# Two resident token halves with sublayers alternating between them, interleaved mixers and 1024-column vector operations

## The chip, the cores and the metric

The kernel runs on all 8 cores of one Trainium2 chip. Each core holds its own tokens and exchanges nothing with the others; weights are read by every core. A core has five engines with queues of their own, each executed in order: TensorE (PE, with weight loads shown as PEld), VectorE (DVE), ScalarE (ACT), GpSimd (POOL) and SyncE (SP, which only issues DMAs here). The metric is the device time in microseconds of the slowest core; lower is better.

## The reference, cut to what matters

Per core there are two halves of 1024 tokens and 1024 channels: half 0 is four context sequences of 256 tokens, half 1 one latent grid of 1024 tokens that also attends to 512 cached keys. Both halves pass the same two layers:

```python
def modulate(x, shift, scale): return x * (1 + scale) + shift
def post_norm_residual(x, out, gate, g, b): return layer_norm(ALPHA * x + gate * out, g, b)

# layer 0, mixer: 1280 projected columns = 512 Fourier, 512 q, 128 k, 128 v
f, q, k, v = split(h @ w_in)
out = concat([real(fft2(f)) in groups of 64, attention(rope(rms(q)), rope(rms(k)), v)]) @ w_out
# layer 1, mixer
bg, cg, xin = split(h @ w_in, 3);  out = (bg * conv3(cg * xin)) @ w_out
# both layers, FFN with D_FF = 2816
a, g = split(conv3(h @ w_up), 2);  out = (silu(g) * a) @ w_down
```

So there are four sublayers for each half: mixer, FFN, mixer, FFN, each ending in a layer norm over the channels, and the next sublayer reads all channels of the normed result. `w_ada` (24 blocks of 512 columns) times the condition vector gives shifts, scales and gates for both halves.

## The kernel before

Activations lie with channels on the partitions and tokens along the free axis: `xT` is 8 chunks of 128 channels by 1024 tokens in f32 (the residual), `actA` the bf16 input of a sublayer, `actT` the 22 chunks inside the FFN. Only one half is resident. `for h in range(2)` runs all four sublayers for half 0 and then loads `x` again and runs them for half 1; the FFN's buffers and the mixer's share one region (`RR`), handed over from stage to stage.

A small recording layer (`Sched`, `MM`, `ACT`, `TT`, `STT`) fixes every engine's order as the code is written, and puts waits on semaphores where tiles depend on each other. So the order of the Python statements is the order on each engine, and an instruction that waits holds up all that stands behind it on its engine. The rows below name helper lines: in the kernel before L367 is `MM`, L370 `TR` (transpose), L373 `ACT`, L376 `TT`, L379 `STT`, L386 `CP`, L409 the weight DMA inside `wload`.

* `wload` fetches weights on the POOL queue (f32 in HBM, cast to bf16 on the way) into one of six slots of 8 KB per partition.
* `mixer_even(h)`: in-projection (8 tiles of 128 tokens; each gives q, k, v and Fourier columns, then an RMS norm, rope and transposes), then the Fourier transform, then attention head by head. In attention `qk2` makes scores for two key tiles, `pv2` does one `Exp` of 1024 columns on ACT and two matmuls with V; `norm` divides by the sums, spread over the partitions by an f32 matmul with a row of ones.
* `ffn`: for each of 11 slots and two blocks of 512 tokens, 32 matmuls; per 512 columns ACT scales the middle tap out of PSUM and DVE adds two shifted taps (`taps_blk`); for half 1 single-column edge instructions join the two blocks. ACT does Silu and POOL the product (`tail`).
* `outproj_ln` multiplies by the output weights, adds the residual (`ln_accum`: STT on DVE, bf16 copy on ACT, square on ACT or POOL) and sums over channels by matmuls with a constant (`ln_flush_one`). The layer norm is then finished block by block (`ln_fin_stats`, and `ln_fin_chunk`: two DVE products of 512 columns and two ACT scalings). Block 0's is spread over block 1's matmuls; block 1's stands alone, and the next sublayer's matmuls need all 8 of its chunks.
* `w_ada` is done by `bg_step`, a block at a time, in half 0's mixer and first FFN.

## Time and profile before

| | |
|---|---|
| time, median of 3 runs | 2203.05 us (2182.46 to 2298.19) |
| profiled execution, its own time (span of its slowest core, core 7) | 2272.3 us |
| the same execution, core 3 | span 2180.2 us |
| busy on core 3: PE, DVE, ACT, POOL | 1693.9, 1113.4, 946.2, 457.2 us |
| busy share on core 3: PE, DVE, ACT, POOL | 78%, 51%, 43%, 21% |

The profile lists one execution on every core. The cores of a die behave alike, and cores 4 to 7 were granted a lower TensorE clock than cores 0 to 3 for part of the time. The table of windows gives, for a stretch, its length, the time in which PE, PEld, DVE, ACT and POOL were busy with the number of their instructions, the granted clock as a share of full speed, the mean busy share of the 16 DMA engines and the GB/s that they moved; a row of the timeline gives start, duration, engine, line, operation, tiles, shapes and, in brackets, the engine's idle time before it and what ended it. "x22" behind a row means 22 instructions merged into one.

### The profile page before, as it was taken

Reading aid. Unit: us, or ns where it says so; the run is one execution under the profiler, and the core shown is the slowest. Engines: PE = TensorE matmul, PEld = TensorE weight load, DVE = VectorE, ACT = ScalarE, POOL = GpSimd, SP = SyncE. Lnnn points to the kernel's source line nnn. Section 1 sums busy time; section 2 is a strip of 40 time slices with the busy share of each in tenths; the row PEclk is TensorE's granted clock in tenths of the full one; section 3 lists DMA queues with packets and bytes.
Section 4 is the critical chain, followed back from the end, with each engine's and each line's share of the span. In section 5 each row is a group of like instructions: output and inputs, shape, how many; then the busy total and the mean of one; then the engine's idle time right before and its main releaser. Section 6 shows DMA issues by size and latency. Waiting matters only on the chain.

```text
span 2272.3 us, 26015 instructions; the slowest of 8 cores (2158.5 to 2272.3 us)
## 1 busy us (share of the span) xinstructions
PE 1819.5 (80%) x7840; PEld 755.9 (33%) x7840; DVE 1117.1 (49%) x1840; ACT 947.1 (42%) x1435; POOL 457.3 (20%) x364
## 2 busy tenths in 40 slices
PE   0566787998999979999626777788887989788886
PEld 0232233443434334444213322223333433333332
DVE  1241256666154367761516200037996364689925
ACT  1243354333253264442422366646442442554424
POOL 1000032333022123440010000021433030233310
PEclk9885577777778778888757887889998999999988
DMA  9651625887178114463191600001556296135531
GB/s 198 100 86 24 89 27 76 103 112 109 31 70 97 19 19 56 57 88 51 49 194 17 93 0 0 0 1 19 75 72 99 26 88 80 19 41 72 84 56 74
DMA packets 218279, 146.03 MB, mean 64 GB/s; under 512 B 55328, under 2 KB 213920, under 8 KB 218144
## 3 DMA queue, kind: packets, MB, share of 16 engines
q0 software_dynamic: 210944, 125.58, 42.3%
q1 hardware_dynamic: 7200, 18.79, 2.6%
q8 instruction: 68, 1.11, 0.2%
q14 instruction: 67, 0.55, 0.1%
HBM read 260.48 MB, written 9.44 MB: 119 GB/s over the span
## 4 chain that ended last, share of the span: by engine, by line
PE 54%; DVE 18%; issue 10%; ACT 9%; DMA 7%; POOL 1%; DVEq 1%; ACTq 0%; POOLq 0%
PE psall L367 53%; DVE RR L379 8%; ACT RR L373 6%; DVE ntmp L376 3%; DMA slot<-w_in_a 3%; DVE RR L376 2%; DMA slot<-w_up 2%; DMA slot<-w_ada 1%; ACT xTs L373 1%; ACT actA L373 1%; DVE xTs L379 1%; DVE RR L386 1%; ACT rstd_sb L373 1%; POOL RR L376 1%; DVEq L167 1%
## 5 line engine op out<-in xcount | busy, mean ns | idle before, releaser
L367 PE MATMUL psall<-actA,slot 128*128 128x512 bf16 x3840 | 955.6, 415 | 77.5 <-DVE RR L379 25.4
L367 PEld LDWEIGHTS psall<-actA,slot 128*128 128x128 bf16 x3840 | 397.3, 104 | 621.6 <-issue 413.6
L379 DVE SCALAR_TENSOR_TENSOR RR<-psall,vec,RR 128x510 f32<-128x510 f32 (+2 forms) x792 | 531.4, 686 | 147.8 <-ACT RR L373 108.0
L367 PE MATMUL psall<-RR,slot 128*128 128x512 bf16 x1664 | 428.6, 417 | 35.7 <-POOL RR L376 12.9
L373 ACT ACTIVATE RR<-psall,vec 128x512 f32<-128x512 f32 x352 | 231.7, 686 | 309.8 <-PE psall L367 298.6
L376 POOL TENSOR_TENSOR RR<-RR 128x1024 bf16<-128x1024 f32 x88 | 205.8, 2348 | 499.5 <-ACT RR L373 397.7
L367 PEld LDWEIGHTS psall<-RR,slot 128*128 128x128 bf16 x1664 | 174.3, 105 | 271.6 <-issue 180.7
L379 DVE SCALAR_TENSOR_TENSOR xTs<-psall,dv,xTs 128x512 f32<-128x512 f32 x128 | 95.8, 749 | 318.8 <-PE psall L367 318.8
L373 ACT ACTIVATE RR<-psall 128x512 f32<-128x512 f32 (+8 forms) x296 | 130.6, 465 | 268.2 <-PE psall L367 246.5
L367 PE MATMUL psall<-RR 128*128 128x512 bf16 (+3 forms) x512 | 165.3, 456 | 86.8 <-ACT RR L373 85.6
L373 ACT ACTIVATE zb<-xTs 128x512 bf16<-128x512 f32 x128 | 79.8, 627 | 342.7 <-DVE xTs L379 330.6
L373 ACT ACTIVATE RR<-RR 128x1024 f32<-128x1024 f32 (+1 forms) x136 | 107.2, 804 | 185.9 <-DVE RR L379 104.0
L367 PE MATMUL psall<-slot,actA 128*128 128x512 bf16 (+1 forms) x384 | 96.4, 420 | 87.2 <-DMA slot<-w_in_a 76.1
L376 DVE TENSOR_TENSOR actA<-psall,RR 64x256 bf16<-64x256 f32 (+1 forms) x48 | 24.5, 511 | 279.4 <-ACT RR L373 270.4
L373 ACT ACTIVATE RR<-psall,negb 128x1024 bf16<-128x1024 f32 (+1 forms) x128 | 126.7, 1005 | 64.5 <-PE psall L367 60.7
L376 POOL TENSOR_TENSOR zsq<-xTs 128x512 bf16<-128x512 f32 x64 | 69.6, 1088 | 405.6 <-DVE xTs L379 390.9
L373 ACT ACTIVATE xTs<-ntmp,dv 128x512 f32<-128x512 f32 x128 | 103.5, 808 | 55.5 <-DVE ntmp L376 54.4
L367 PEld LDWEIGHTS psall<-RR 128*128 128x128 bf16 (+1 forms) x512 | 48.8, 118 | 213.0 <-issue 202.8
L376 DVE TENSOR_TENSOR ntmp<-ntmp,nmr_sb 128x512 f32<-128x512 f32 x128 | 99.0, 773 | 13.3
L376 DVE TENSOR_TENSOR ntmp<-xTs,rstd_sb 128x512 f32<-128x512 f32 x128 | 87.6, 684 | 7.1 <-ACT actA L373 6.8
L367 PEld LDWEIGHTS psall<-slot,actA 128*128 128x128 bf16 x384 | 42.9, 114 | 137.7 <-issue 120.7
L367 PE MATMUL psall<-zb,cbfs 128*128 128x512 bf16 x128 | 52.6, 411 | 44.2 <-ACT zb L373 44.1
(69 smaller groups left out, 982.6 us busy)
## 6 DMA issues: line engine op xcount, KB each, us to landing
slot<-w_up POOLq DMA_DIRECT2D x88, 512.0 KB, 8.2
slot<-w_ada POOLq DMA_DIRECT2D x24, 1024.0 KB, 12.0
slot<-w_down POOLq DMA_DIRECT2D x16, 1024.0 KB, 11.0
slot<-w_in_c POOLq DMA_DIRECT2D x48, 256.0 KB, 5.6
xTs<-xT SPq DMA_DIRECT2D x16, 512.0 KB, 12.9
yT<-xTs SPq DMA_DIRECT2D x16, 512.0 KB, 3.5
slot<-w_down POOLq DMA_DIRECT2D x8, 768.0 KB, 12.8
slot<-w_in_a POOLq DMA_DIRECT2D x4, 1024.0 KB, 27.9
```

Of the source, the lines that this page charges most:

```text
L167: eng.wait_ge(sem, val)
L367: S.op("pe", lambda e: e.matmul(ps_ap, lhsT, rhs, start=start, stop=stop), reads, writes)
L373: S.op("act", lambda e: e.activation(out=out, in_=in_, func=func, scale=scale, bias=bias), reads, writes)
L376: S.op(eng, lambda e: e.tensor_tensor(out=out, in0=in0, in1=in1, op=op), reads, writes)
L379: S.op("dve", lambda e: e.scalar_tensor_tensor(out=out, in0=in0, scalar=scalar, in1=in1, op0=op0, op1=op1), reads, writes)
L386: S.op(eng, lambda e: e.tensor_copy(out=out, in_=in_), reads, writes)
```

## The change

Both halves stay resident (`xT[0]`, `xT[1]`, `actA[0]`, `actA[1]`; `actT` and the convolution buffers are shared), and the program is written sublayer by sublayer: half 0, then half 1. `outproj` no longer finishes its layer norm. It leaves nine closures in a list `bgq` (the last sums with the statistics, then eight chunks), and the next sublayer, of the other half, runs them between its own matmuls through `bg()`. Vector and scalar instructions cover 1024 columns, over two PSUM banks at once, instead of 512.

The mixers of layer 0 are generators that are advanced in turn: half 0's attention and Fourier transform between half 1's in-projection, half 1's Fourier transform and twelve `w_ada` blocks between its attention's steps. The attention takes two heads for one key tile in a step, V carries 64 columns of ones so that the sums come out of the same matmul on 64 partitions, and the Fourier transform computes half of the spectrum and mirrors it. Rope's products and some copies go to POOL. Weights are laid out on the host so that a block is one contiguous run per partition, and come through a ring of 12 granules of 2 KB (`pump`, `wget`, `wdone`), a `w_up` chunk taking two, a `w_down` chunk three. `x` is read twice: into staging buffers for the modulation at the start, and as the residual later.

```diff
-    bg_until(4)
-    derive_in(0)
-    bg_issue()
-    for h in range(2):
-        load_x(h)
-        modulate_in(0, h)
-        mixer_even(h)
-        handoff(mix_tiles, ffn_tiles)
-        ffn(0, h, last=False)
-        mixer_conv(h)
-        ffn(1, h, last=True)
-        store_y(h)
+    for g in range(4):
+        ada_first(g, g)
+        modulate(0, 2 * g, "dve")
+        modulate(0, 2 * g + 1, "act")
+    for c in range(8):
+        LD(xst[c][:, :], x_in[:, c, T:2 * T], [txst[c]])
+    for i, _ in enumerate(inproj(0, [(0, 1, 2), (3, 4, 5)], [6, 7])):
+        if i % 3 == 2 and ada_state["g"] < 12:
+            modulate(1, i // 3, "pool")
+            ada_step(6 + i // 3 % 2)
...
+    ap = attn_p(4, 6)
+    dp = dft_p(7)
+    next(ap)
+    for i, _ in enumerate(inproj(1, [(0, 1, 2)], [3])):
+        if i % 3 != 2:
+            next(ap, None)
+            next(ap, None)
+        if i % 3 != 0:
+            next(dp, None)
...
+    ds = dft_s(6)
+    for i, _ in enumerate(attn_s()):
+        if i % 24 in (8, 18) and ada_state["g"] < 24:
+            ada_step(7)
+        elif i % 24 in (0, 12) and i > 0:
+            next(ds, None)
...
+    st = ln_new(0, 0, G1, LG1, LB1, LGA, LBA)
+    outproj(st, 8, actA[0], tA[0], 1, keep=True)
+    st = ln_new(1, 0, G1, LG1, LB1, LGA, LBA)
+    outproj(st, 8, actA[1], tA[1], 1, keep=True)
+    for h in range(2):
+        bg_until(h)
+        ffn_up(0, h)
+        st = ln_new(h, 0, G2, LG2, LB2, LGB, LBB)
+        outproj(st, NHC, actT, tact, 1)
+    for h in range(2):
+        bg_until(h)
+        conv_in(h)
+        st = ln_new(h, 1, G1, LG1, LB1, LGA, LBA)
+        outproj(st, 8, actT, tact, 1)
+    for h in range(2):
+        bg_until(h)
+        ffn_up(1, h)
+        st = ln_new(h, 1, G2, LG2, LB2, None, None)
+        outproj(st, NHC, actT, tact, 1)
+    bg_until(1)
...
+    def ln_chunk(st, d):
+        xs = xT[h][:, d, :]
+        TT(xs, xs, rstd_sb[:, :], ALU.mult, [tx[h][d], trstd], [tx[h][d]])
+        TT(xs, xs, nmr_sb[:, :], ALU.add, [tx[h][d], tnmr], [tx[h][d]])
+        if st["hg"] is not None:
+            ACT(actA[h][:, d, :], xs, AF.Identity, ...)
+        ACT(xs, xs, AF.Identity, ...)
+        if st["hg"] is None:
+            ST(y_out[:, d, h * T:(h + 1) * T], xs, [tx[h][d]])
+
+    def ln_end(st):
+        bgq.append((tag, lambda: (ln_flush(st, 7), ln_stats())))
+        for d in range(8):
+            bgq.append((tag, lambda d=d: ln_chunk(st, d)))
...
+    def ffn_up(l, h):
+        for c in range(NHC):
+            v, tl = wget()
+            for part in range(2):
+                pair = pairrot.next()
+                for blk in range(2):
+                    for k in range(8):
+                        MM(PS[2 * pair + blk][:, :], v[:, k, part, :], actA[h][:, k, blk * 512:(blk + 1) * 512], ...)
+                if part == 1:
+                    wdone()
+                ACT(y[:, :], PP(pair), AF.Identity, tpp(pair) + [tvec], [ty], scale=w[1])
+                STT(Y3[:, :, 1:W], P3[:, :, 0:W - 1], w[0], Y3[:, :, 1:W], ALU.mult, ALU.add, rd, [ty])
+                STT(Y3[:, :, 0:W - 1], P3[:, :, 1:W], w[2], Y3[:, :, 0:W - 1], ALU.mult, ALU.add, rd, [ty])
+                while pend:
+                    pend.pop(0)()
+                if len(bgq) > 8:
+                    bg()
+                elif part == 1:
+                    bg()
```

How this moves instructions stands in three places. The first is PE at the end of the mixer of layer 0, where the up projection of the FFN begins. `zb` and `zsq` are the layer norm's inputs, `cbfs` its constant matrix. Before, the last four single matmuls close the norm of block 1, and the 128 behind them read its result:

```order
L367 MATMUL psall<-actA,slot 128x512 x8
L367 MATMUL psall<-zb,cbfs 128x512
L367 MATMUL psall<-zsq,cbfs 128x512
L367 MATMUL psall<-zb,cbfs 128x512
L367 MATMUL psall<-zsq,cbfs 128x512
L367 MATMUL psall<-actA,slot 128x512 x128
```

In the change, at the same place (`actA_60` is half 1's, `actA` half 0's input):

```order
L395 MATMUL psall<-actA_60,w_out_a_122 128x512 x16
L395 MATMUL psall<-zb_55,cbfs 128x512
L395 MATMUL psall<-zsq_58,cbfs 128x512
L395 MATMUL psall<-zb_55,cbfs 128x512
L395 MATMUL psall<-zsq_58,cbfs 128x512
L395 MATMUL psall<-actA,w_up 128x512 x16
L395 MATMUL psall<-zb,cbfs 128x512
L395 MATMUL psall<-zsq,cbfs 128x512
L395 MATMUL psall<-zb,cbfs 128x512
L395 MATMUL psall<-zsq,cbfs 128x512
L395 MATMUL psall<-actA,w_up 128x512 x16
L395 MATMUL psall<-actA,w_up_124 128x512 x32
```

Half 1's last norm sums now stand behind 16 matmuls of half 0's FFN, and the matmuls behind them need nothing of that norm.

The second place is DVE there, in an FFN of half 1. `ntmp` (before) and `xTs` (change) are the layer norm's products, `RR` and `cvb` the convolution's outputs. Before, the norm's products end before the first taps:

```order
L376 TENSOR_TENSOR ntmp<-ntmp,nmr_sb 128x512
L376 TENSOR_TENSOR ntmp<-xTs,rstd_sb 128x512
L376 TENSOR_TENSOR ntmp<-ntmp,nmr_sb 128x512
L379 SCALAR_TENSOR_TENSOR RR<-psall,vec,RR 128x511 x2
L386 COPY tmp_small<-psall 128x1
L379 SCALAR_TENSOR_TENSOR RR<-psall,vec,RR 128x511 x2
L386 COPY tmp_small<-psall 128x1
```

In the change they alternate:

```order
L407 SCALAR_TENSOR_TENSOR cvb_67<-psall,vec,cvb_67 128x1023 x2
L404 TENSOR_TENSOR xTs<-xTs,rstd_sb 128x1024
L404 TENSOR_TENSOR xTs<-xTs,nmr_sb 128x1024
L407 SCALAR_TENSOR_TENSOR cvb<-psall,vec,cvb 128x1023 x2
L407 SCALAR_TENSOR_TENSOR cvb_65<-psall,vec,cvb_65 128x1023 x2
L404 TENSOR_TENSOR xTs<-xTs,rstd_sb 128x1024
```

A chunk of the other half's norm now stands between the taps of one FFN chunk and of the next, in the first nine of the 22 chunks; the single-column copies are gone.

The third place is PE in half 1's attention. Before (one head; `RR` holds q, k, v and the probabilities, `onesf` the row of ones):

```order
L367 MATMUL psall<-RR,onesf 64x512
L367 MATMUL psall<-RR 128x512 x22
L367 MATMUL psall<-RR 65x512 x2
L367 MATMUL psall<-RR,onesf 128x512
L367 MATMUL psall<-RR 128x512 x2
```

In the change:

```order
L395 MATMUL psall<-qT_71,kT_73 128x512 x2
L395 MATMUL psall<-dfts,fS_69 128x512 x8
L395 MATMUL psall<-pT_94,va_75 128x512 x2
L395 MATMUL psall<-qT_71,kT_73 128x512 x2
L395 MATMUL psall<-pT,va_75 128x512 x2
L395 MATMUL psall<-qT_71,kT_73 128x512 x2
L395 MATMUL psall<-pT_93,va_75 128x512 x2
L395 MATMUL psall<-qT_71,kT_73 128x512 x2
L395 MATMUL psall<-scT,w_ada_112 128x2 x32
```

Fourier matmuls (`dfts`) and `w_ada` blocks now stand between a score and its use, and the f32 matmuls with `onesf` are gone.

## Rows read from the trace of the kernel before

**Rows 1.** Cores view: span, and mean granted TensorE clock

```profile
core 3: 2180.2 us, clock 0.890
core 7: 2272.3 us, clock 0.832
```

**Rows 2.** Windows, core 3: stretch, length, busy us (count): PE, PEld, DVE, ACT, POOL; clock, DMA

```profile
0.00:67.00 67.00, 3.97 (x128) 3.75 (x128) 8.20 (x19) 12.88 (x18) 9.10 (x14) 1.00 1.07 191
67.00:149.00 82.00, 52.26 (x362) 27.05 (x362) 32.43 (x80) 25.96 (x73) 5.78 (x7) 0.82 0.60 82
...
164.00:275.00 111.00, 75.56 (x384) 27.04 (x384) 16.05 (x42) 44.15 (x96) 7.01 (x8) 0.52 0.37 48
714.00:769.00 55.00, 39.54 (x162) 16.00 (x160) 30.38 (x38) 24.83 (x37) 17.43 (x17) 0.94 0.00 0
769.00:939.00 170.00, 157.05 (x705) 69.85 (x706) 136.73 (x191) 91.44 (x127) 64.31 (x41) 0.96 0.53 69
1040.00:1089.00 49.00, 6.03 (x14) 1.96 (x15) 11.42 (x14) 17.12 (x23) 8.23 (x10) 0.50 1.01 235
1089.00:1174.00 85.00, 44.80 (x221) 22.46 (x219) 55.31 (x125) 21.63 (x63) 4.37 (x5) 0.80 0.44 66
1174.00:1206.00 32.00, 31.86 (x144) 14.44 (x144) 2.16 (x6) 9.55 (x16) 1.75 (x2) 0.94 0.55 82
1206.00:1403.00 197.00, 145.38 (x422) 43.79 (x420) 13.95 (x22) 120.69 (x126) 0.00 (x0) 0.80 0.00 0
1734.00:1824.00 90.00, 85.50 (x384) 37.68 (x383) 53.75 (x60) 38.51 (x57) 20.17 (x23) 0.96 0.85 97
```

**Rows 3.** Timeline, core 3, PE: 22 dense matmuls, and a single one

```profile
2153.14 4.91 PE L367 MATMUL psall<-RR,slot 128*128 128x512 bf16 x22
...
2160.40 0.38 PE L367 MATMUL psall<-zsq,cbfs 128*128 128x512 bf16 x1
```

**Rows 4.** Groups of instructions by form, core 3: busy us, mean ns | idle before

```profile
L379 DVE SCALAR_TENSOR_TENSOR RR<-psall,vec,RR 128x511 f32<-128x511 f32 x352 | 260.4, 744 | 23.0 <-ACT RR L373 4.7
L373 ACT ACTIVATE RR<-psall,vec 128x512 f32<-128x512 f32 x352 | 231.3, 686 | 268.4 <-PE psall L367 258.3 <-POOL RR L376 10.1
L376 POOL TENSOR_TENSOR RR<-RR 128x1024 bf16<-128x1024 f32 x88 | 205.9, 2349 | 466.4 <-ACT RR L373 366.3 <-DVE RR L379 100.1
L373 ACT ACTIVATE RR<-psall,negb 128x1024 bf16<-128x1024 f32 x96 | 104.6, 1111 | 54.6 <-PE psall L367 53.9
L379 DVE SCALAR_TENSOR_TENSOR RR<-tmp_small,vec,RR 128x1 f32<-128x1 f32 x88 | 57.1, 649 | 9.2
L379 DVE SCALAR_TENSOR_TENSOR RR<-RR,vec 128x1024 f32<-128x1024 f32 x16 | 20.6, 1286 | 12.1 <-ACT RR L373 11.2
L376 DVE TENSOR_TENSOR RR<-RR 128x1024 bf16<-128x1024 f32 x16 | 19.6, 1225 | 2.0 <-DVE RR L379 0.5
L379 DVE SCALAR_TENSOR_TENSOR RR<-psall,vec,RR 128x1 f32<-128x1 f32 x88 | 18.4, 210 | 0.2 <-issue 0.2
```

**Rows 5.** Timeline, core 3, PE at the start: w_ada blocks 1 and 4, first projection

```profile
27.18 0.99 PE L367 MATMUL psall<-scT,slot 128*128 128x2 bf16 x32 [27.18 <-DMA slot<-w_ada]
...
47.71 0.99 PE L367 MATMUL psall<-scT,slot 128*128 128x2 bf16 x32 [6.75 <-DMA slot<-w_ada]
67.31 3.57 PE L367 MATMUL psall<-slot,actA 128*128 128x512 bf16 x8 [18.61 <-DMA slot<-w_in_a]
```

**Rows 6.** Timeline, core 3, ACT in half 1's attention at half clock

```profile
1273.15 1.11 ACT L373 ACTIVATE RR<-psall,negb 128x1024 bf16<-128x1024 f32 x1 [1.16 <-PE psall L367]
1274.86 1.11 ACT L373 ACTIVATE RR<-psall,negb 128x1024 bf16<-128x1024 f32 x1 [0.59 <-PE psall L367]
```

**Rows 7.** Windows as in Rows 2: core 7, then core 3's same work, then core 7 later

```profile
285.00:1175.00 890.00, 781.51 (x3181) 321.77 (x3178) 465.43 (x647) 356.78 (x511) 220.98 (x172) 0.77 0.50 71
...
285.00:1040.00 755.00, 656.33 (x3172) 291.90 (x3170) 448.77 (x634) 338.86 (x488) 212.69 (x162) 0.94 0.54 69
...
1571.00:1731.00 160.00, 142.05 (x646) 61.76 (x644) 146.96 (x283) 72.14 (x100) 63.59 (x39) 1.00 0.51 69
```

More of the change, by code:

```diff
@@ L351, in handoff @@
+    adaw = [at("w_ada", [128, 8, 4, 128], BF16, o_x[1] + 8192 * i) for i in range(4)]
+    tadaw = [Tile("adaw%d" % i) for i in range(4)]
     def handoff(old, new):
@@ L1084, in build_program @@
+    for h in range(2):
[4 more added lines that the diff above has]
+    bg_until(1)
+    assert ring["got"] == len(wseq) and not bgq
     S.finish()
```

1256 lines of the change are left out of this document (592 added, 664 removed).

## The prediction

> **What bounds the kernel now.** I read the cores first: core 7 spans 2272.3 us and core 3 2180.2 in one execution, with granted clocks 0.832 and 0.890 [rows 1]. All durations below are core 3's: its span lies 22.9 us under the median of the runs, and I add these 22.9 at the end. A measurement of this kernel can tell about 2% from no change.
>
> The windows by stage come next [rows 2]; the reader is to see how far each stage is from one matmul after the other. Twenty-two dense matmuls of 512 columns start within 4.91 us less the last one's 0.38, the length of a single one: (4.91 - 0.38)/21 = 0.216 us each [rows 3]. A stage that kept this pace would be bound by TensorE. The convolution mixer's in-projection comes near (384 in 90 us, 0.234), the fastest FFN up projection less so (705 in 170 us, 0.241), and the short out projection with its layer norm not at all (162 in 55 us, 0.340). Outside these sublayers TensorE mostly waits: 67 us before the first projection; 52.3 busy of 82 in half 0's in-projection; 111 us in its attention at granted clock 0.52; 49 us between the halves; 44.8 of 85 in half 1's in-projection; 197 in its attention at 0.80. No other engine is near full over the span. So the kernel is bound by chains between engines around a TensorE that could be dense.
>
> I split core 3's span: mixers of layer 0 up to their output projection, 0 to 275 and 1040 to 1403 = 638 us; everything else, 2180 - 638 = 1542 us, is output projections, FFNs, the convolution mixer and their norms.
>
> **The change, part by part.**
>
> *Dense part.* It holds four up projections of 22 x 32 = 704 matmuls, four down projections of 352 + 32 for the norm's sums, two conv in-projections of 384 and four short output projections of 128 + 32: 5,760 matmuls, none removed. At 0.216 they take 1244 us [rows 3]; at the fastest FFN's 0.241 they would take 1388 [rows 2]. These are the bounds. The layer norm's chain no longer stands before the next matmuls, since those are the other half's. What remains:
>
> (a) Larger operations. A tap costs 0.744 us per 511 columns out of PSUM [rows 4]; 1023 columns from PSUM do not occur before. From below 512/0.96 more, from above twice 0.744 = 1.49; the row of 1024 columns from SBUF has 1.286 [rows 4], nearest in shape, so I take 1.28. An FFN chunk then needs 4 x 1.28 = 5.1 us of DVE against 32 x 0.216 = 6.9 of TensorE; ACT needs 2 x 1.11 (its 1024-column Exp out of PSUM [rows 4]) plus Silu, about 3.3; POOL 2.35 [rows 4]. TensorE leads.
>
> (b) The other half's norm in DVE's queue. A chunk adds two products of 1.225 [rows 4]: 5.1 + 2.5 = 7.6, over 6.9, in eight of 22 chunks, plus one chunk with the statistics, where DVE waits about 2.4 us for two ACT operations with the next taps behind it. PSUM pairs let TensorE run ahead one or two parts, so of 8 x 0.7 + 2.4 + 1 = 9 us I count 5 per up projection. The convolution's chunk is longer (48 x 0.216 = 10.4 us against about 9 of DVE): nothing there.
>
> (c) Waits of DVE on POOL. The one-column tap with both inputs in SBUF takes 649 ns on average, the same with an input in PSUM 210 [rows 4]: 0.44 us of waiting, while POOL works a third of the time. The norm's products have both inputs in SBUF and now run beside POOL's 2.35 us product; 32 chunks x 2 x 0.44 = 28 us, of which the second of a pair rarely waits: 16 us in all, 4 per up projection. The Trainium skill ("SBUF — State Buffer", "Who interferes with whom") calls the port pair of VectorE and GpSimd an exclusive lock, held for the whole instruction, against a VectorE operation with two SBUF inputs. By that rule alone each chunk could wait for a whole POOL product, an estimate of 32 x 2.35 = 75 us instead of 16.
>
> (d) Seams between sublayers, 11 of them. Behind the last chunk's matmuls stand ACT 1.1, two taps 2.6, Silu 1.1 and POOL 2.35 = 7.1 us, against 21 matmuls that don't need that chunk, 4.5 us: about 3 us each, 33 in all; and perhaps half of the seams end in a stretch at half clock, 2 us each on average, 22. Before, each sublayer had such stretches.
>
> Sum: 1244 + 4 x 9 + 33 + 22 = 1335 us, 0.232 per matmul, against 1542 less the last norm.
>
> *Last norm.* Nothing covers it: statistics about 7 us, flush 3, eight chunks of 2 x 1.225 = 20, last scaling and store 6: 36 us.
>
> *Start and half 0's in-projection.* The first `w_ada` block was used at 27.2 us, behind 4 MB of `x`, the fourth at 47.7, 6.84 each [rows 5]; two more blocks and `w_in_a` took 19.6 more, 6.53 per megabyte written [rows 5], with the DMA engines full [rows 2]. The change puts 2.6 MB of `w_in_a` right behind the fourth block, but 4 MB of half 1's `x` as well, 27.2 - 6.8 - 2 = 18 us: 47.7 + 18 + 16 = 82 us. Then eight `w_ada` blocks, one after each of the eight tiles, at 6.53 = 52, and 3 to finish: 137 us, against 149 before. Bounds: 119 if the second `x` hides, 164 if the tiles keep their 82 us [rows 2].
>
> *Half 1's in-projection with half 0's attention and Fourier transform.* Before 85 + 111 and 15 for the transform = 211 us, the upper bound (nothing overlaps). Below stands the fullest engine: DVE 55.3 + 16.1 [rows 2] and about 12 of copies for the transform, less 14 that goes to POOL, = 69. With waits between five engines in fixed order I take 95.
>
> *Half 1's attention and Fourier transform.* Before 32 + 197 us. Exp paces it at 1.06 to 1.11 us but at half clock TensorE does: one per 1.71 us (1273.15 to 1274.86 [rows 6]). In the change 96 Exp x 1.06 = 102 us on ACT, eight norms that each stop ACT for about 2.75 (matmul, two Ln, one Exp), 22, and 16 pieces of the transform at about 1 us of delay: 140. TensorE needs (384 + 80) x 0.216 + 12 blocks x 0.99 [rows 5] = 112 of these, so it is fuller than before and I expect mostly full clock. Bounds 130 and 96 x 1.71 + 22 = 186; I take 150.
>
> **The sum.** 137 + 95 + 150 + 1335 + 36 = 1753 us; with the 22.9, 1776; I give 1775.
>
> **Rivals.**
>
> *The die's clock gives it back.* Core 7 was granted 0.77 from 285 to 1175 and 1.00 later; the same work took core 3 755 us at 0.94, so this cost a factor 890/755 = 1.18 [rows 7]. For it: TensorE will be denser on every core at once. Against it: core 3 kept its clock through equally dense work. If the whole dense part had this clock: 1335 x 0.18 = 240 more, 2015; if half of it, 1895. The Trainium skill ("TensorE: Matmul & The Clock Gate", Part 1) says that a die falls to 13/16 of the clock once three of its four cores run dense matmuls. By that rule all cores would be slowed throughout, an estimate of 1244 x 16/13 = 1531 for the matmuls, 287 more. The trace agrees for core 7 (0.77 over a stretch with stalls) and disagrees for core 3.
>
> *The mixers don't overlap.* Every wait of a fixed order holds up all three generators; PSUM has one set of banks for half 1's in-projection, so a tile must be normalised before the next begins. For it: ACT waits between these small operations in both stages now. At the old lengths, 211 and 229: 1775 + 116 + 79 = 1970.
>
> *Slower: the norms between the matmuls stall TensorE.* DVE and ACT serve both halves in order, and a late statistic holds up the taps that free PSUM. If the dense part ran at the short output projection's 0.340, it would take 1958, in all 2400. It turns slower than before once the average passes 0.306 us ((1335 + 428)/5760). Against it: DVE has 5.1 of 6.9 us in 13 of 22 chunks to recover, and the conv stage already ran at 0.234 with 54 of 90 us of DVE [rows 2].
>
> *The smaller weight ring* (24 KB against 48) is hidden by the matmuls: at 6.53 us per megabyte written [rows 5] a `w_up` block (0.5 MB) needs 3.3 of its chunk's 6.9 us and a `w_down` block (0.7 MB) 4.6 of 10.4, with three or more blocks ahead. I add nothing; without this cover the 160 blocks of the dense part would cost 1 to 5 us each, some 500.
>
> **How the numbers follow.** Forecast 0.60, with a range of its own of 1690 to 1865 from the bounds (start -18/+27, second stage -20/+60, attention -20/+36, dense -60/+50, not all at once). Clock 0.20, mixers not overlapping 0.13, slower 0.03, and 0.04 for still faster. The range 1680 to 1905 takes in the milder half of the second and third cases. All cases but the slower one lie more than 2% under 2203: faster 0.95, same 0.02, slower 0.03.
>
> **What would show it.** In the new profile: TensorE above 0.9 busy from the first output projection to the last, at about 0.23 us per matmul; no gap over some 5 us at a seam; DVE above 0.9 in the first nine chunks of an up projection and below it after; the norm's products at times far over 1.23 us beside POOL; the first projection near 82 us; Exp at about 1.1 to 1.5 us apart. Wrong would be a die at 0.8 for most of the span, a mixer part over 450 us, or PE idle that ends on DVE in the FFN.

## Result and the profile after

The changed kernel takes 1940.0 us (median of 4 runs, 1939.2 to 1941.1), against 2194.1 for the kernel before in the same comparison (median of 4 runs). Runs in which a die was granted a lower clock are left out of the ratio, 0.886 with a 95% interval of 0.883 to 0.890, and of the times and ratios of the experiments below. The kernel is faster, as forecast, but it gains 254 us where 1775 would have been 419, and it lies above the range.

The cores of the profiled execution, the slowest and the fastest:

```profile
core 3: 1939.5 us, clock 0.936
...
core 7: 1927.2 us, clock 0.943
```

No core has the low clock that core 7 had before [rows 1]. The time of this execution, 1941.1 us, is 1.6 us over the span of its slowest core, so the 22.9 us that the sum added were not a fixed cost: they were the distance between the median of several executions and one core of another. The windows of core 3, columns as in rows 2:

```profile
0.00:46.00 46.00, 4.09 (x129) 3.88 (x130) 3.93 (x19) 3.98 (x4) 8.84 (x17) 1.00 0.95 184
46.00:151.00 105.00, 50.67 (x444) 27.07 (x443) 30.39 (x81) 18.61 (x48) 18.74 (x41) 0.86 0.89 173
151.00:287.00 136.00, 80.09 (x466) 44.89 (x467) 82.35 (x172) 51.47 (x117) 45.55 (x83) 0.85 0.21 47
287.00:438.00 151.00, 125.52 (x855) 53.08 (x855) 23.62 (x45) 115.52 (x117) 10.37 (x22) 0.95 0.56 103
...
522.00:718.00 196.00, 164.09 (x711) 70.78 (x710) 133.26 (x107) 96.34 (x91) 62.46 (x45) 0.94 0.39 65
718.00:804.00 86.00, 82.66 (x378) 36.95 (x376) 11.94 (x10) 13.20 (x16) 15.92 (x18) 0.98 0.39 67
...
1082.00:1176.00 94.00, 85.75 (x395) 37.99 (x393) 58.97 (x51) 27.38 (x25) 8.02 (x14) 1.00 0.44 65
1176.00:1222.00 46.00, 35.96 (x156) 15.63 (x154) 18.86 (x17) 16.93 (x19) 8.96 (x10) 0.89 0.30 52
1636.00:1816.00 180.00, 160.60 (x714) 70.13 (x713) 130.86 (x105) 83.41 (x79) 60.48 (x43) 0.96 0.43 87
1903.00:1940.00 37.00, 1.80 (x6) 0.32 (x4) 22.20 (x19) 16.04 (x14) 1.04 (x1) 0.54 0.28 114
```

The rows are: start; half 0's in-projection; half 1's in-projection with half 0's mixers; half 1's attention; an up projection; a down projection; the convolution's in-projection; its output projection; the last up projection; the last norm.

| stage | forecast | measured | miss |
|---|---|---|---|
| start and half 0's in-projection | 137 | 151 | 14 |
| half 1's in-projection, half 0's mixers | 95 | 136 | 41 |
| half 1's attention and transform | 150 | 151 | 1 |
| four up projections, 166 each with norm and seam terms | 664 | 755 | 91 |
| rest of the dense part | 671 | 710 | 39 |
| last norm | 36 | 37 | 1 |
| outside the span | 22.9 | 0.5 | -22 |

On core 3 the mixers thus went from 638 us to 438, 200 of the 240 us by which its span fell; the rest of the kernel, where the prediction saw 171 us, went only from 1542 to 1465 + 37 = 1502. The largest miss is the up projection. A down projection takes 86 us and is dense, an up projection takes 196, and none of its engines is full: TensorE 164 us, VectorE 133, ScalarE 96. The timeline of one chunk with a chunk of the other half's norm in it (`xTs` is the residual of the other half, `cvb` the buffer of the taps):

```profile
572.62 5.24 DVE L407 SCALAR_TENSOR_TENSOR cvb<-psall,vec,cvb 128x1020 f32<-128x1020 f32 x4 [3.78 <-ACT cvb L401]
...
577.77 1.22 DVE L404 TENSOR_TENSOR xTs<-xTs,rstd_sb 128x1024 f32<-128x1024 f32 x1
579.09 1.23 DVE L404 TENSOR_TENSOR xTs<-xTs,nmr_sb 128x1024 f32<-128x1024 f32 x1
580.41 1.24 ACT L401 ACTIVATE actA<-xTs,dv 128x1024 bf16<-128x1024 f32 x1 [5.95 <-DVE xTs L404]
581.74 1.24 ACT L401 ACTIVATE xTs<-xTs,dv 128x1024 f32<-128x1024 f32 x1
582.89 1.09 ACT L401 ACTIVATE cvb<-psall,vec 128x1024 f32<-128x1024 f32 x1
...
584.09 5.24 DVE L407 SCALAR_TENSOR_TENSOR cvb<-psall,vec,cvb 128x1020 f32<-128x1020 f32 x4 [3.78 <-ACT cvb L401]
...
586.90 3.15 PE L395 MATMUL psall<-actA,w_up 128*128 128x512 bf16 x7 [4.41 <-DVE cvb L407]
```

Read it as a loop: four taps 5.24, two products of the norm 2.45, two scalings of the norm on ScalarE 2.5, then the read of the next part's PSUM pair 1.09, which stands behind the scalings in ScalarE's queue, then the next taps, 11.47 us after the last ones (572.62 to 584.09). VectorE idles 3.78 us in it, ScalarE 5.95, TensorE up to 4.41. The first chunk, which also holds the statistics, takes 16.3 us; chunks without a norm start every 6.91 us. In the last up projection, where a norm has no `actA` scaling, the loop takes 10.15 us, one scaling less. The waits of TensorE, over the whole span (total, times, longest), say the same, and name the same pattern at the convolution's end (`actT`):

```profile
PE psall L395 <- DVE cvb L407: 93.0, 31, 5.5
...
PE psall L395 <- DVE actT L404: 20.1, 2, 10.1
```

The sizes that the prediction had to assume stand in the groups by form:

```profile
L407 DVE SCALAR_TENSOR_TENSOR cvb<-psall,vec,cvb 128x1023 f32<-128x1023 f32 x176 | 223.5, 1281 | 100.7 <-ACT cvb L401 87.3 <-PE psall L395 3.8 <-issue 0.4
L404 POOL TENSOR_TENSOR actT<-cvb,cvb 128x1024 bf16<-128x1024 f32 x88 | 206.8, 2350 | 497.4 <-ACT cvb L401 459.9 <-DVE cvb L407 37.5
L401 ACT ACTIVATE cvb<-psall,vec 128x1024 f32<-128x1024 f32 x176 | 195.2, 1109 | 180.7 <-PE psall L395 163.7 <-POOL actT L404 16.9
L404 DVE TENSOR_TENSOR xTs<-xTs,nmr_sb 128x1024 f32<-128x1024 f32 x64 | 83.6, 1306 | 7.4 <-DVE xTs L404 0.9
L404 DVE TENSOR_TENSOR xTs<-xTs,rstd_sb 128x1024 f32<-128x1024 f32 x64 | 77.7, 1215 | 0.0
```

Taps 1.281, ScalarE's reads 1.109, GpSimd 2.350: as assumed. Not the sizes, but the order in two queues was missed. The mean of 1306 ns hides two kinds of product, taken up below.

### The profile page after: what moved, and what is told of

It reads as the page before. It is cut to its first block, busy times and chain, and to the rows that moved or that the text cites. A ratio compares the mean times of both kernels' runs of the same rounds, so it can differ in the third digit from the quotient of the medians.

```text
span 1939.5 us, 22167 instructions; the slowest of 8 cores (1927.2 to 1939.5 us)
## 1 busy us (share of the span) xinstructions
PE 1562.5 (81%) x7650; PEld 699.2 (36%) x7650; DVE 941.7 (49%) x988; ACT 754.4 (39%) x841; POOL 445.8 (23%) x463
## 4 chain that ended last, share of the span: by engine, by line
PE 47%; DVE 18%; ACT 14%; issue 11%; DMA 5%; POOL 2%; another core or an unknown queue 1%; DVEq 0%; SPq 0%; ACTq 0%; POOLq 0%
PE psall L395 47%; DVE xTs L404 6%; ACT cvb L401 6%; DVE cvb L407 6%; DMA nv<-vst 3%; ACT actA L401 2%; DMA xst<-xT 2%; ACT pT L401 2%; DVE cvb L404 1%; DVE qn L404 1%; POOL rt L404 1%; ACT rstd_sb L401 1%; ACT lnr L401 1%; DVE cvb L411 1%
## 5 line engine op out<-in xcount | busy, mean ns | idle before, releaser
L395 PE MATMUL psall<-actA,w_up 128*128 128x512 bf16 x2816 | 649.0, 393 | 103.4 <-DVE cvb L407 93.0
L407 DVE SCALAR_TENSOR_TENSOR cvb<-psall,vec,cvb 128x1023 f32<-128x1023 f32 (+1 forms) x352 | 446.8, 1280 | 218.1 <-ACT cvb L401 195.1
L395 PEld LDWEIGHTS psall<-actA,w_up 128*128 128x128 bf16 x2816 | 280.4, 101 | 470.4 <-issue 167.6
L395 PE MATMUL psall<-actT,w_down 128*128 128x512 bf16 x1408 | 316.9, 386 | 13.4 <-POOL actT L404 13.4
L404 POOL TENSOR_TENSOR actT<-cvb,cvb 128x1024 bf16<-128x1024 f32 x88 | 206.8, 2350 | 497.4 <-ACT cvb L401 459.9
L401 ACT ACTIVATE cvb<-psall,vec 128x1024 f32<-128x1024 f32 x176 | 195.2, 1109 | 180.7 <-PE psall L395 163.7
L395 PEld LDWEIGHTS psall<-actT,w_down 128*128 128x128 bf16 x1408 | 139.4, 99 | 186.3 <-issue 25.4
L395 PE MATMUL psall<-actA,w_in_c 128*128 128x512 bf16 x768 | 168.0, 379 | 15.9 <-ACT cvb L401 15.1
L401 ACT ACTIVATE pT<-psall,negbs 128x1024 bf16<-128x1024 f32 x96 | 103.5, 1112 | 37.3 <-PE psall L395 36.5
L401 ACT ACTIVATE cvb<-cvb 128x1024 f32<-128x1024 f32 x88 | 92.4, 1050 | 16.3 <-DVE cvb L407 16.2
L404 DVE TENSOR_TENSOR xTs<-xTs,nmr_sb 128x1024 f32<-128x1024 f32 x64 | 83.6, 1306 | 7.4 <-DVE xTs L404 0.9
L395 PE MATMUL psall<-actT,w_out_c 128*128 128x512 bf16 x256 | 62.0, 398 | 20.1 <-DVE actT L404 20.1
## 6 DMA issues: line engine op xcount, KB each, us to landing
w_ada<-w_ada POOLq DMA_DIRECT2D x24, 1024.0 KB, 11.2
```

Of the source, the lines that this page charges most:

```text
L395: S.op("pe", lambda e: e.matmul(ps_ap, lhsT, rhs, start=start, stop=stop), reads, writes)
L401: S.op("act", lambda e: e.activation(out=out, in_=in_, func=func, scale=scale, bias=bias), reads, writes)
L404: S.op(eng, lambda e: e.tensor_tensor(out=out, in0=in0, in1=in1, op=op), reads, writes)
L407: S.op("dve", lambda e: e.scalar_tensor_tensor(out=out, in0=in0, scalar=scalar, in1=in1, op0=op0, op1=op1), reads, writes)
```

## Experiments on the up projection and the convolution

All are edits of the changed kernel. **Scalings deferred.** A norm's scalings go into a list that is emptied behind ScalarE's read of the next part (in the convolution, behind the copy `u`):

```diff
 def ln_chunk(st, d):
...
     TT(xs, xs, nmr_sb[:, :], ALU.add, [tx[h][d], tnmr], [tx[h][d]])
+    dact.append(lambda: ln_scale(st, d))
...
     ACT(y[:, :], PP(pair), AF.Identity, tpp(pair) + [tvec], [ty], scale=w[1])
+    dflush()
```

> Base is the changed kernel (1940 us). Edit: in the up projections and the convolution, the two ScalarE scalings that end a chunk of the other half's norm are emitted behind the ScalarE read of the next part's PSUM pair instead of ahead of it; same instructions, same counts. Theory A (a loop through two in-order queues: taps, norm products, scalings, the next part's ScalarE read, the next taps; 11.5 us per chunk with a norm, while neither VectorE at 7.6 nor ScalarE at 6 is full): a chunk with a norm falls from 11.5 to about 7.6 to 8.5 us, the first up projection from 196 to about 165 to 170 us, the kernel by 100 to 140 us to 1800 to 1840. Rival B (VectorE itself is the bound beside GpSimd, or the products are longer there): chunks stay above 10 us and the time within 30 us of 1940.

Measured: 1845.1 us, ratio 0.842 (0.838 to 0.845): theory A, a little under its number (95 us less, not 100 to 140). The timeline of TensorE shows what is left:

```profile
561.22 3.61 PE L395 MATMUL psall<-actA,w_up 128*128 128x512 bf16 x16 [1.42 <-DVE cvb L407]
...
571.06 3.61 PE L395 MATMUL psall<-actA,w_up 128*128 128x512 bf16 x16 [1.42 <-DVE cvb L407]
```

Two parts, a chunk, take 9.84 us, not 7.6 to 8.5: only half of the loop is open, since the second part's read still stands behind the scalings. The convolution, with one such read of PSUM per chunk, falls from 94 to 84.7 us, its output projection from 46 to 36.4, near the 83 and 35 us that 384 and 160 matmuls take at 0.216.

**One part further back.**

```diff
-    dflush()
+    if part == 1:
+        dflush()
```

> Base is the kernel with the deferred scalings (1845 us). Edit: in the up projections the two scalings of a norm's chunk go one part further back, behind the ScalarE read of the next chunk's second part. There the deferred kernel still took 9.8 us per chunk with a norm: the read of the second part stood behind the two scalings and Silu. Theory A (the loop through the two queues is the whole cost; VectorE's 7.6 us is what is left): 7.6 to 8.0 us per chunk, 4 x 8 x 2 = 50 to 65 us less, 1780 to 1795. Rival B (another wait of the same loop comes last, such as ScalarE's read behind GpSimd's product): 9 us or more per chunk, 1820 to 1845.

Measured: 1782.4 us, ratio 0.815 (0.811 to 0.819): theory A. TensorE in the first up projection:

```profile
525.17 48.84 PE L395 MATMUL psall<-actA,w_up 128*128 128x512 bf16 x224 [0.99 <-DVE rstd_sb L407]
574.55 7.07 PE L395 MATMUL psall<-actA,w_up 128*128 128x512 bf16 x32 [0.54 <-DVE cvb L407]
...
589.76 83.04 PE L395 MATMUL psall<-actA,w_up 128*128 128x512 bf16 x384 [0.54 <-DVE cvb L407]
```

This is the prediction's picture of term (b): 7.6 us per chunk is VectorE's work, and the free PSUM pairs hide all but the last three chunks' share of it. The four up projections take 161.7, 161.1, 156.3 and 157.8 us, 637 in all, and the forecast was 664; the rest of the dense part takes about 673, and the forecast was 671. The order of two ScalarE operations, in the up projections and the convolution, was worth 158 us.

**No interleaving in the FFN.** The norm is emitted whole ahead of each up projection (one of the two places):

```diff
     bg_until(h)
+    bg_until(1 - h)
     ffn_up(0, h)
```

> Base is the changed kernel (1940 us). Edit: ahead of each of the four up projections the other half's norm is emitted whole, not a chunk at a time between the matmuls; TensorE may still run ahead of it by the free PSUM pairs. Theory A (a chunk with a norm costs 4.6 us more than one without, nine chunks, so some 36 to 41 us per up projection; the norm alone, 7 us of statistics and eight times 2.45 us of products, is about 30, of which two to four parts of 3.46 us are covered): the same or faster, by 20 to 90 us, 1850 to 1920. Rival B (the interleaving is worth what the prediction gave it, the norm of 30 us hidden for 9): slower by 4 x 20 = 80 us or more, over 2020.

Measured: 1892.4 us, ratio 0.864 (0.861 to 0.868), *faster* than the changed kernel by 48 us: theory A, rival B is out. TensorE in the first up projection:

```profile
514.19 13.97 PE L395 MATMUL psall<-actA,w_up 128*128 128x512 bf16 x64
548.89 11.32 PE L395 MATMUL psall<-actA,w_up 128*128 128x512 bf16 x43 [20.73 <-DVE cvb L407]
```

Four parts run ahead, then TensorE waits 20.7 us once, and every later chunk takes 6.9. As written, hiding the norm between matmuls cost more than leaving it bare.

**Taps at the old width**, two pieces of 512 columns:

```diff
-    ACT(y[:, :], PP(pair), AF.Identity, tpp(pair) + [tvec], [ty], scale=w[1])
+    for b in range(2):
+        ACT(y[:, 512 * b:512 * b + 512], PP(pair)[:, 512 * b:512 * b + 512], AF.Identity,
+            [tps[2 * pair + b], tvec], [ty], scale=w[1])
...
+        STT(Y3[:, :, 1:W], P3[:, :, 0:W - 1], w[0], Y3[:, :, 1:W], ALU.mult, ALU.add, rd, [ty])
```

> Base is the changed kernel (1940 us). Edit: in the up projections the ScalarE read and the two taps of each part are made in two pieces of 512 columns (as wide as in the kernel before, but with no one-column edge operations, since both PSUM banks are complete). A chunk needs 8 x 0.744 = 5.95 us of VectorE instead of 4 x 1.28 = 5.1, and 4 x 0.686 instead of 2 x 1.11 of ScalarE reads. Theory A (width itself matters only where the loop of a norm's chunk is on the path): chunks without a norm stay at 6.91 us, chunks with one get 0 to 1.2 us longer, in all 0 to 45 us, 1940 to 1985. Rival B (the width is what makes the up projection dense): chunks without a norm grow over 7.2 us as well, 60 us or more, over 2000.

Measured: 1995.0 us, ratio 0.911 (0.908 to 0.914), 55 us slower. Chunks without a norm keep their 6.9 us and those with one grow to 13.1:

```profile
559.71 9.61 PE L395 MATMUL psall<-actA,w_up 128*128 128x512 bf16 x32 [6.28 <-DVE cvb L407]
572.81 9.88 PE L395 MATMUL psall<-actA,w_up 128*128 128x512 bf16 x32 [3.50 <-DVE cvb L407]
```

So theory A holds in its mechanism (the width matters only inside the loop), and its size was 1.6 us per chunk instead of at most 1.2. The one-column edge operations of before were not brought back, so what they cost is not shown here.

**A product on GpSimd**, on top of the second deferral:

```diff
-    TT(xs, xs, nmr_sb[:, :], ALU.add, [tx[h][d], tnmr], [tx[h][d]])
+    TT(xs, xs, nmr_sb[:, :], ALU.add, [tx[h][d], tnmr], [tx[h][d]], eng='pool' if hold[0] else 'dve')
```

> Base is the kernel with the scalings two parts back. Edit: besides, in the up projections and the convolution the second product of each norm chunk (the addition of the mean's term, float32, 1024 columns, both inputs in SBUF) runs on GpSimd instead of VectorE. VectorE then needs 5.1 + 1.2 = 6.3 us per chunk, GpSimd 2.35 + about 2.4 = 4.7, TensorE 6.9. Theory A (VectorE's sum of operations bounds the chunk once the loop is gone, and the port that the two engines share costs little, as the 1.31 against 1.22 us of the changed kernel say): chunks with a norm at 6.9 to 7.1 us, 15 to 25 us less. Rival B (the shared port: products of both engines wait for each other): VectorE's products and taps beside GpSimd get longer, and the time is the same or up to 30 us more.

Measured: 1777.8 us, ratio 0.814 (0.810 to 0.819), the same within the interval. On core 3 every chunk from the second on takes 6.9 us (672 matmuls, 21 chunks, in one piece), as theory A said, and the up projections 625 us instead of 637; the PSUM pairs had already hidden the rest.

```profile
533.48 145.47 PE L395 MATMUL psall<-actA,w_up 128*128 128x512 bf16 x672 [0.74 <-DVE rstd_sb L407]
```

Whether the two engines hold each other up, rival B's point, this run can't tell: in its up projections and convolutions no product of VectorE ran while one of GpSimd did. Nor can the 1.31 against 1.22 us that theory A leaned on, since that mean holds two kinds (term (c) below). In the kernel it was made from the engines do meet:

```profile
555.39 1.23 DVE L404 TENSOR_TENSOR xTs<-xTs,nmr_sb 128x1024 f32<-128x1024 f32 x1
555.51 3.32 POOL L404 TENSOR_TENSOR actT<-cvb,cvb 128x1024 bf16<-128x1024 f32 x1 [3.75 <-ACT cvb L401]
...
822.97 2.34 POOL L404 TENSOR_TENSOR actT<-cvb,cvb 128x1024 bf16<-128x1024 f32 x1 [3.75 <-ACT cvb L401]
823.19 3.20 DVE L404 TENSOR_TENSOR xTs<-xTs,nmr_sb 128x1024 f32<-128x1024 f32 x1 [0.46 <-DVE xTs L404]
```

The one that starts second pays: 27 of 88 GpSimd products take about 3.3 us instead of 2.35, and one product of VectorE 3.20 instead of 1.23, in a chunk that takes 10.0 us instead of 7.6. Taps, which read PSUM, keep their 1.28 us beside GpSimd. So part of the 12 us may be that these meetings are gone, and not only that VectorE has less to do.

## Experiments on the mixers

**Mixers one after the other.**

```diff
 for i, _ in enumerate(inproj(1, [(0, 1, 2)], [3])):
-    if i % 3 != 2:
-        next(ap, None)
-        next(ap, None)
-    if i % 3 != 0:
-        next(dp, None)
...
-    elif i % 24 in (0, 12) and i > 0:
-        next(ds, None)
```

> Base is the changed kernel (1940 us). Edit: half 1's in-projection, half 0's attention and half 0's Fourier transform run one after the other, and half 1's Fourier transform behind its attention; same work, no interleaving of mixers. In the changed kernel the two stages last 119 and 178 us. Theory A (the interleaving of the mixers is worth what separates these from the lengths of before, 211 and 229 us): 100 to 145 us slower, 2040 to 2085. Rival B (the fixed order stops all three generators so often that the overlap gives little): within 40 us of 1940.

Measured: 2032.9 us, ratio 0.930 (0.924 to 0.937), 93 us slower, close under theory A's 100. The windows, stage after stage: in-projection, attention, transform of half 0; attention, transform of half 1:

```profile
151.00:256.00 105.00, 58.99 (x244) 26.57 (x245) 53.52 (x106) 16.54 (x50) 41.89 (x75) 0.76 0.19 40
256.00:317.00 61.00, 29.93 (x133) 16.60 (x132) 13.56 (x33) 33.76 (x61) 0.00 (x0) 0.50 0.00 0
317.00:352.00 35.00, 16.20 (x51) 4.93 (x50) 12.49 (x25) 1.17 (x3) 0.20 (x2) 0.50 0.04 8
352.00:499.00 147.00, 112.30 (x767) 44.44 (x765) 12.33 (x27) 114.98 (x117) 10.33 (x21) 0.92 0.58 113
499.00:527.00 28.00, 18.96 (x83) 7.63 (x84) 11.38 (x17) 2.07 (x4) 0.00 (x0) 1.00 0.47 151
```

105 + 61 + 35 = 201 us become 136 when interleaved, 147 + 28 become 151. Half 0's attention and transform stand at granted clock 0.50 when alone and at 0.85 when interleaved, so part of the 65 us is the clock and not the overlap. The overlap of half 1's attention with its transform is nearly complete; that of the second stage is not. In-projection alone needs 105, so the forecast of 95 for all three could not be reached with this order. That is also 20 us more than the 85 of the kernel before [rows 2], while GpSimd's busy time in it grew from 4.4 to 41.9 us; no run moved that work back. Its tiles come every 11 us, and each ends in transposes that wait for GpSimd:

```profile
184.88 0.80 PE L398 MATMUL psall<-cbfs,q 128*128 128x128 bf16 x6 [3.66 <-POOL q L404]
...
195.90 0.49 PE L398 MATMUL psall<-cbfs,q 128*128 128x128 bf16 x6 [3.03 <-POOL q L404]
```

Five runs asked what sets this pace. (One step from tile to tile in the stage takes 16 to 20 us in each of these kernels; the figures per tile leave it out.) **Two sets of PSUM banks** for it, without interleaving:

```diff
-    for i, _ in enumerate(inproj(1, [(0, 1, 2)], [3])):
+    for i, _ in enumerate(inproj(1, [(0, 1, 2), (4, 5, 6)], [3])):
```

> Base is the kernel with the mixers one after the other (2033 us), where half 1's in-projection takes about 108 us by itself. Edit: it gets two sets of PSUM banks in turn, (0, 1, 2) and (4, 5, 6), which the interleaved attention would occupy; nothing else. Theory A (with one set a tile's matmuls wait until VectorE and ScalarE have read the tile before): that stage falls to 80 to 90 us, its length in the kernel before, the kernel to about 2010. Rival B (the chain of small operations of a tile on VectorE and GpSimd sets the pace whatever the banks): the stage stays above 100 us.

Measured, on core 3: the stage takes from 147 to 254 us, 107, and tiles follow every 11.1 us: rival B, for the stage alone the banks don't matter. **Transposes later**, in the changed kernel:

```diff
     part(pkv, 1024, 256)
-    while pend:
-        pend.pop(0)()
...
     ACT(fS[h][:, i, :], PS[pf][:, :], AF.Copy, [tps[pf]], [tfS[h][i]])
+    while pend:
+        pend.pop(0)()
```

> Base is the changed kernel (1940 us). Edit: in both in-projections the transposes of q and k of a tile are issued at the end of the next tile's matmuls (behind its third part) instead of behind its second part; nothing else. In the stage from 141 to 287 us TensorE waits 33 us for GpSimd in front of such transposes, with the interleaved attention queued behind them. Theory A (a tile's chain of small operations over ScalarE, VectorE and GpSimd takes 12 to 14 us, and TensorE's order makes everything behind the transposes wait for its end): the stage gets 15 to 30 us shorter, 1910 to 1925. Rival B (that chain itself, a tile at a time, sets the pace, and the other work only fills its gaps): within 8 us of 1940.

Measured: 1940.1 us, ratio 0.883 (0.878 to 0.889), the same. The first output projection starts at 425 us on the mean of the eight cores. In the changed kernel it starts at 435, but in the five kernels of the section above, whose code is the same up to this point, at 427 to 430, so a few us are gained at most: rival B.

**The same without interleaving:**

```diff
+    while pend:
+        pend.pop(0)()
     pend.append(do_tr)
```

> Base is the kernel with the mixers one after the other, where a tile of half 1's in-projection takes 10.7 us. Edit: the transposes of a tile and VectorE's three copies of them go behind the next tile's third part, as tried on the changed kernel. Theory A (VectorE's copies of tile i stand ahead of its sums for tile i+1, so two tiles' chains follow each other instead of overlapping): 8 to 9 us per tile, the stage about 15 to 20 us shorter. Rival B (the chain runs into the next wait of the same kind): 10 us or more per tile.

Measured: 2024.9 us (one run), 8 us less than with the mixers one after the other; the stage is 13 us shorter and a tile takes 8.0 to 9.2 us:

```profile
183.98 0.50 PE L398 MATMUL psall<-cbfs,q 128*128 128x128 bf16 x6
192.55 0.49 PE L398 MATMUL psall<-cbfs,q 128*128 128x128 bf16 x6 [2.04 <-POOL va L414]
```

Theory A, a little under its number: the stage alone is again paced by an order in the queues. The edit moves the transposes on TensorE and VectorE's copies together, so it doesn't tell which of the two queues it was. **One attention step per tile instead of two:**

```diff
-    if i % 3 != 2:
+    if i % 3 == 0:
         next(ap, None)
         next(ap, None)
```

> Base is the changed kernel (1940 us). Edit: one attention step of half 0 instead of two is put beside each tile of half 1's in-projection; the other eight run alone behind it, at 3.8 us each. Theory A (each interleaved step is a loop of 6 to 7 us through ScalarE, VectorE and TensorE, two of them make the 14 us of a tile): a tile takes 11 to 12 us, the eight steps about 31, the stage 139 + 16 - 20 to 24 for the steps' own place: within 10 us of 1940. Rival B (the tile's own chain sets the 14 us and the steps only fill gaps): tiles stay at 13 us or more and the eight steps come on top, 1960 to 1975.

Measured: 1945.5 us, ratio 0.890 (0.886 to 0.894). A tile takes 10.7 to 11.2 us, no more than alone:

```profile
181.80 0.49 PE L398 MATMUL psall<-cbfs,q 128*128 128x128 bf16 x6 [2.79 <-POOL q L404]
192.70 0.49 PE L398 MATMUL psall<-cbfs,q 128*128 128x128 bf16 x6 [2.79 <-POOL q L404]
```

Theory A: one step per tile is free, the second makes a tile 14.1 us, as in the changed kernel; what is saved is paid behind. **Both edits together:**

> Base is the kernel with one step per tile. Edit: besides, the later transposes. Theory A of the two runs before: a tile falls to 9 to 10 us, 15 to 20 us less than with one step per tile alone. Rival B: within 8 us of it.

Measured: 1940.0 us, ratio 0.887 (0.885 to 0.889), 5 us less than with one step per tile. A tile takes 9.7 us on average, as theory A said, but the time is rival B's: what the tiles gain is waited for elsewhere in the stage. Where, stays open. One candidate stands in the windows: over 132 us of this stage core 3 was granted 0.85 of the clock in the changed kernel, 0.81 with the later transposes, 0.78 with one step per tile and 0.76 with both. No run separates it. What the runs show is that two sets of banks don't help the stage alone and that no engine is full in it in the changed kernel (VectorE, the fullest, 82 of 136 us). That waits in the in-order queues pace it fits, but none of these three edits made the interleaved kernel faster.

**The start.** Eight `w_ada` blocks move from half 0's in-projection to the stage behind it:

```diff
-    if i % 3 == 2 and ada_state["g"] < 12:
+    if i % 3 == 2 and i < 24:
         c = i // 3
         modulate(1, c, "pool")
-        ada_step(6 + c % 2)
...
+    if i % 3 == 0 and i < 24:
+        ada_step(7)
```

> Base is the changed kernel (1940 us). Edit: the eight 1 MB blocks of w_ada that it uses one after each tile of half 0's in-projection are used in the stage behind it (half 1's in-projection with half 0's attention), one after each tile; the vectors that depend on them are made behind that stage. In the changed kernel the DMA engines are 0.92 busy from 46 to 141 us and 0.24 from 141 to 287. Theory A (half 0's in-projection is held by DMA traffic: 8 MB of w_ada at about 6 us each): that stage ends some 15 to 25 us earlier, 1915 to 1925. Rival B (it is held by the queue on SyncE: the stores of half 0's v wait behind eight loads of half 1's x, which wait for staging buffers): within 8 us of 1940.

Measured: 1931.9 us, ratio 0.883 (0.879 to 0.886): 8 us less, rival B by its number. The trace says more: the transposes of half 0's last tile come at 134.5 us, against 147 to 158 in the changed kernel and those five, so theory A's shorter stage is there; but half 1's tiles, which now share their stage with the blocks, are 14 to 16.5 us apart instead of 14, and some 10 us are given back. Then the loads of half 1's `x` behind the first stores:

```diff
-    for c in range(8):
-        LD(xst[c][:, :], x_in[:, c, T:2 * T], [txst[c]])
...
+    if c < 4:
+        for cc in (2 * c, 2 * c + 1):
+            LD(xst[cc][:, :], x_in[:, cc, T:2 * T], [txst[cc]])
+    else:
+        modulate(1, 2 * c - 8, "pool")
+        modulate(1, 2 * c - 7, "dve")
```

> Base is the kernel with the late w_ada blocks. Edit: besides, the loads of half 1's x are issued behind the stores of half 0's first four tiles, two after each tile, and the eight modulations follow after tiles 5 to 8, half of them on VectorE. Theory A (DMA traffic holds the stage): like the kernel with the late w_ada blocks, within 8 us. Rival B (the stores stuck behind the loads hold it; ScalarE's copy of v waited 23 us for one): a further 10 to 20 us, some 1900 to 1915.

Measured: 1924.1 us, ratio 0.880 (0.875 to 0.884): 8 us less again, the edge of theory A (within 8) and short of rival B's 10. The transposes of half 0's second and third tile are 24.9 us apart in the changed kernel (89.84 and 114.78), 12.4 with the late blocks and 6.8 here. So traffic and the stuck stores each held a part of that wait; the second edit alone was not tried. The first output projection starts at 419 us on the mean of the cores, against 427 to 435 without the two edits.

**All edits of both lists** (the two scalings, GpSimd's product, `w_ada`, the loads), and these with the later transposes:

> All edits so far in one kernel: scalings two parts back in the up projections, deferred in the convolution, the norm's second product on GpSimd, the late w_ada blocks and the stores of v ahead of the loads of half 1's x. Base: 1778 us without the two last. Theory A (the edits act on different stages and add up): 16 to 20 us less, 1755 to 1765. Rival B (the shorter start is given back where the blocks of w_ada now go, or ends in a common time): 1772 or more.

> Base is the kernel with all edits (1764 us undisturbed). Edit: the later transposes on top. Theory A: 15 to 30 us less, 1735 to 1750. Rival B: within 8 us, 1756 to 1772.

Measured: 1767.0 us, ratio 0.808 (0.801 to 0.816), for the first: 11 us less than with GpSimd's product alone, between its theories (16 to 20, or at most 6) and nearer theory A. The second took 1756.2 us (one run), 8 to 11 us less: rival B. The gains add up for the most part, and the two are some 175 to 185 us faster than the changed kernel.

## Why the prediction was right and wrong

**The bound and the direction: right.** TensorE could be dense: with the order of the scalings changed, its up projections ran at the forecast pace. In the kernel as it was changed, that part of the gain was left lying.

**Term (b), the other half's norm in the queues: wrong, and the main miss.** The prediction said that "a chunk adds two products of 1.225: 5.1 + 2.5 = 7.6" and counted 5 us per up projection. It added up one engine's operations and asked whether the sum fits under TensorE's 6.9. It listed ScalarE's load, but not the norm's two scalings in it, and above all not their place: ahead of the read that the next taps need. With that order the chunk costs the loop, 11.5, not the fuller engine's 7.6. Eight chunks by 4.6 us, 3.2 in the last up projection, are 135 of the 147 us by which the four up projections exceed their matmuls at 0.216, where (b), (c) and the seams had 56. With the order changed, the prediction's number came out (637 us against 664). The loop at the convolution's end gave most of the other 39 us: 20.1 us of the wait above stand in its two seams, where the last chunk's chain queues behind a norm chunk, and the conv stage lost its "nothing there" the same way, 94 us against 84.7.

**Term (a), sizes: right**, each within 1%. The worth of the width was not what it seemed: outside the loop the old width, without its edge operations, costs nothing.

**Term (c), waits on POOL: the wait is real, its mean misread.** The 0.44 us mixed two kinds: in the kernel before, 64 of the 88 one-column taps with both inputs in SBUF took 0.22 us, and 24, all beside a GpSimd product, 1.79. In the changed kernel 56 of the 64 second products took 1.225 us, and eight, all beside GpSimd's squares in an output projection, 1.875: 5 us in all, where 16 were counted.

```profile
492.32 1.76 POOL L404 TENSOR_TENSOR zsq<-xTs 128x512 bf16<-128x512 f32 x1 [9.89 <-DVE xTs L407]
...
493.29 1.88 DVE L404 TENSOR_TENSOR xTs<-xTs,nmr_sb 128x1024 f32<-128x1024 f32 x1
```

In the up projections, where term (c) put its price, no product of the norm ran beside one of GpSimd: the loop kept them apart. The Trainium skill ("SBUF — State Buffer", "Who interferes with whom") has an exclusive lock between VectorE and GpSimd, by which the prediction estimated 75 us; the traces agree with the lock (3.20 us beside a GpSimd product of 2.34, shown above), and the estimate failed because the products hardly met.

**Term (d) and the ring: about right.** Down projections took 86 to 88 us, 88 forecast; `w_up` landed 5.7 us after its issue and no dense matmul waited for it. The 22 us for half clock at the seams no run prices by itself.

**Second stage, 95 us: wrong.** The step that failed is taking "the fullest engine" as the floor and 26 us for the waits. The floor was the chain of a tile: 105 us when the stage runs alone, and a hint of it stood in the trace before, 85 us for half 1's in-projection at 55.3 us of VectorE [rows 2]. Beside two attention steps a tile took 14.1 us instead of 11, which gave most of the rest of the 136.

**Third stage, 151 against 150: right in number, in part by luck.** It counted Exp at 1.06 us as the pace. The 96 Exps start 1.66 us apart in the median, each of 1.11, and ScalarE is busy 115.5 of the 151 us; between them it waits for TensorE's scores:

```profile
340.43 1.12 ACT L401 ACTIVATE pT<-psall,negbs 128x1024 bf16<-128x1024 f32 x1 [0.32 <-PE psall L395]
342.09 1.12 ACT L401 ACTIVATE pT<-psall,negbs 128x1024 bf16<-128x1024 f32 x1 [0.55 <-PE psall L395]
```

What sets the 1.66 us was not tried.

**Start.** First matmul of the projection at 46 instead of 82 us, yet the end at 151 instead of 137: the loads of half 1's `x` came behind `w_in_a`, not ahead of it, and held up the stores on the same queue. ScalarE's copy of v waited 23.1 us for one.

**Rivals.** The low clock (0.20) did not come, on any core. That the mixers don't overlap (0.13) is half true, 41 of 116 us in the second stage and none in the third. The rival on the slower side had the right mechanism, norms that stall TensorE through the queues, but for 8 chunks of 22 and not for all: the dense part ran at 1465/5760 = 0.254 us per matmul, against 0.232 forecast and 0.306 for its break-even. A rival between the two, the same stall in the chunks that hold a norm, was missing, and the range was too narrow for want of it. Two of the prediction's own signs say the same: PE idle that ends on DVE in the FFN (93.0 us), its sign of being wrong, and gaps over 5 us at a seam (10.1 us at the convolution's end); and VectorE, which should have been above 0.9 in the chunks with a norm, was busy 7.7 of 11.5 us.

## What to carry to other kernels

When work of another stage is put between the instructions of a loop, don't add up engines: write down, for each in-order queue, what the inserted instruction stands in front of, and follow the cycle through all queues back to its start; the cycle's length is the price. Insert the consumer far enough behind its producer that no engine meets an instruction whose input is still being made: here one part later was not enough (9.84 us per chunk), two parts were (7.6). A stage that is far from full on every engine before the change may be such a cycle already, as half 1's in-projection was; then its length in this order, not its fullest engine, is what to put down as the floor for overlapping it.

## What was not expected of the hardware

The changed kernel's cores were granted 0.936 to 0.943 of the clock, though TensorE was busier than before (81% of core 3's span against 78%). In the profiled execution of the kernel with all edits of both lists, cores 2 and 3 were granted less in the first up projection (both 0.80 in its first 93 to 95 us) and full clock in the second, while core 4 did the same work near full clock. Windows, core 3, then core 4:

```profile
507.00:600.00 93.00, 89.85 (x338) 36.71 (x337) 65.01 (x53) 58.97 (x54) 48.94 (x32) 0.80 0.46 76
...
775.00:931.00 156.00, 153.54 (x712) 69.31 (x710) 121.18 (x97) 93.38 (x87) 79.07 (x51) 1.00 0.43 75
```

```profile
502.00:600.00 98.00, 93.55 (x425) 41.52 (x424) 78.71 (x63) 69.43 (x65) 56.41 (x37) 0.98 0.50 82
```

The up projection took 181 us on core 3 and 159 on core 4. The Trainium skill ("TensorE: Matmul & The Clock Gate", Part 1) has a die fall to 13/16 of its clock once three of its cores run dense matmuls. The level agrees (0.80, between the levels of 1.2 and 2.4 GHz); the condition does not, since the other die did all of the same work at about 0.96 over its span in the same execution, and cores 2 and 3 (0.932 and 0.931 over their spans) fell without 0 and 1 (0.959 and 0.957). So the cores of a die need not behave alike, as they did in the kernel before. Nor does density alone decide it: core 7 of the less dense kernel before had 0.77 over 890 us [rows 7]. What does was not tried.
